# The even head's softmax division moves from GpSimd to VectorE

## What was changed

In the first 24 units, VectorE multiplies an even unit's probabilities by the reciprocals right behind making them. GpSimd's loop over the even units is gone, so `inv_ready` counts odd units only and ScalarE waits for half the count. `link` chains each VectorE instruction to the one before through a semaphore; there are 12 more such links in each layer (148 to 160).

```diff
-DVE_CHAIN = 148
+DVE_CHAIN = 160
...
-        inv_ready = per_layer("inv_ready", SMALL)
+        inv_ready = per_layer("inv_ready", SMALL // 2)
...
-                for u, (kind, h, t) in enumerate(UNITS[:SMALL]):
-                    if u % 2:
-                        continue
-                    wait(pool, inv_ready.sem, inv_ready.at(l, u + 1))
-                    pr = probs[:, u % 4, 0:WIDTH[kind]]
-                    pool.tensor_scalar(pr, pr, rowinv[:, u % 4:u % 4 + 1], None, ALU.mult).then_inc(probs_even.sem, 1)
...
-                        act.wait_ge(inv_ready.sem, inv_ready.at(l, u + 1))
+                        act.wait_ge(inv_ready.sem, inv_ready.at(l, u // 2 + 1))
...
+                        elif u % 2:
+                            dve.reciprocal(rowinv[:, col], rowsum[:, col]).then_inc(inv_ready.sem, 1)
                         else:
-                            dve.reciprocal(rowinv[:, col], rowsum[:, col]).then_inc(inv_ready.sem, 1)
+                            pr = probs[:, u % 4, 0:WIDTH[kind]]
+                            link(dve.reciprocal(rowinv[:, col], rowsum[:, col]))
+                            dve.tensor_scalar(pr, pr, rowinv[:, col], None, ALU.mult).then_inc(probs_even.sem, 1)
```

## The computation

```python
def neighborhood_attention(q, k, v, k_ctx, v_ctx, rpb):
    ...
    s_win = jnp.einsum('brqhd,brkchd->bhrqkc', qg, kb).astype(jnp.float32) * scale + bias
    s_win = jnp.where(in_window[:, None, :], s_win, NEG_INF)
    s_ctx = jnp.einsum('brqhd,bhpd->bhrqp', qg, k_ctx).astype(jnp.float32) * scale
    n_win = kh * GRID_W
    s = jnp.concatenate([s_win.reshape(B, H, rows, GRID_W, n_win), s_ctx], axis=-1)
    p = jax.nn.softmax(s, axis=-1).astype(v.dtype)
    p_win = p[..., :n_win].reshape(B, H, rows, GRID_W, kh, GRID_W)
    o = jnp.einsum('bhrqkc,brkchd->brqhd', p_win, vb) + jnp.einsum('bhrqp,bhpd->brqhd', p[..., n_win:], v_ctx)
    return o.reshape(B, N, H * dh)
```

## Baseline

| engine | busy us | share of the span | instructions |
|---|---|---|---|
| TensorE matmul (PE) | 1126.4 | 93% | 4268 |
| TensorE weight load (PEld) | 601.6 | 50% | 4268 |
| VectorE (DVE) | 517.9 | 43% | 1241 |
| ScalarE (ACT) | 282.5 | 23% | 657 |
| GpSimd (POOL) | 235.1 | 20% | 312 |

### Profiler output for the unedited kernel

The page is one execution under the profiler, slowest core; times in us unless marked ns, Lnnn a source line. Parts: engine busy times, 40 slices in busy tenths (PEclk is TensorE's granted clock), DMA queues, the critical chain, the costliest instruction groups (busy, mean ns, idle before and its releaser), DMA issues.

```text
span 1205.0 us, 13470 instructions
## 1 busy us (share of the span) xinstructions
PE 1126.4 (93%) x4268; PEld 601.6 (50%) x4268; DVE 517.9 (43%) x1241; ACT 282.5 (23%) x657; POOL 235.1 (20%) x312
## 2 busy tenths in 40 slices
PE   4899999899999899999899999989899979999996
PEld 0455767455444444454345576654544434444442
DVE  0225454666236443342361535467623643343326
ACT  0321121566011111111151112145601111111111
POOL 1544100311123200000262610032112230000022
PEclk9799999999999999999999999999999989999998
DMA  9859441785405899999667752178300499999954
GB/s 344 320 136 376 152 177 39 285 351 198 175 0 191 324 371 361 368 370 358 247 261 232 293 201 72 35 267 344 123 18 1 176 333 340 362 379 358 360 180 194
DMA packets 63556, 291.40 MB, mean 242 GB/s; under 512 B 9696, under 2 KB 10848, under 8 KB 47568
## 3 DMA queue, kind: packets, MB, share of 16 engines
q1 hardware_dynamic: 33344, 190.87, 42.8%
q0 software_dynamic: 22960, 79.00, 18.9%
q10 hardware_dynamic: 7200, 20.87, 4.4%
HBM read 240.31 MB, written 56.98 MB: 247 GB/s over the span
## 4 chain that ended last, share of the span: by engine, by line
PE 84%; DMA 5%; DVE 4%; issue 2%; POOL 2%; ACT 1%; SPq 0%; POOLq 0%; ACTq 0%; DVEq 0%; PEldq 0%
PE ps L1601 17%; PE ps L1155 13%; PE ps L1456 11%; PE ps L1620 9%; PE ps L1122 5%; PE ps L1115 4%; PE ps L1390 3%; PE ps L1421 2%; PE ps L1401 2%; PE ps L1070 2%; PE ps L1590 2%; DMA arena<-in_w_ada 2%; PE ps L1653 2%; PE ps L1642 1%; PE ps L1142 1%
## 5 line engine op out<-in xcount | busy, mean ns | idle before, releaser
L1601 PE MATMUL ps<-arena 128*128 128x512 f32 x512 | 227.1, 597 | 3.6 <-DVE arena L2642 3.5
L1601 PEld LDWEIGHTS ps<-arena 128*128 128x128 f32 x512 | 97.5, 191 | 126.6 <-issue 122.0
L1155 PE MATMUL ps<-arena 128*128 128x320 f32 x560 | 156.7, 432 | 0.0
L1456 PE MATMUL ps<-arena 128*128 128x512 f32 x320 | 140.4, 594 | 2.4 <-issue 2.4
L1155 PEld LDWEIGHTS ps<-arena 128*128 128x128 f32 x560 | 105.0, 190 | 42.6 <-issue 1.0
L1620 PE MATMUL ps<-arena 128*128 128x512 f32 x256 | 115.4, 594 | 3.6 <-issue 3.6
L2642 DVE COPY arena<-ps 128x512 f32<-128x512 f32 x32 | 22.1, 692 | 217.8 <-PE ps L1590 217.8
L1456 PEld LDWEIGHTS ps<-arena 128*128 128x128 f32 x320 | 59.5, 190 | 74.7 <-issue 74.7
L1620 PEld LDWEIGHTS ps<-arena 128*128 128x128 f32 x256 | 46.1, 190 | 50.4 <-issue 50.4
L1015 POOL DMA_DIRECT2D arena<-expert_in x28 | 14.9, 533 | 265.5 <-PE ps L1590 265.2
L1956 ACT ACTIVATE arena<-ps 128x256 f32<-128x256 f32 x32 | 12.3, 384 | 189.7 <-PE ps L1601 189.7
(11 more groups left out here) (314 smaller groups left out, 1552.4 us busy)
## 6 DMA issues: line engine op xcount, KB each, us to landing
arena<-in_w SPq DMA_DIRECT2D x96, 1024.0 KB, 9.3
arena<-in_w_ada SPq DMA_DIRECT2D x48, 1024.0 KB, 7.0
expert_in<-arena POOLq DMA_DIRECT2D x2, 8192.0 KB, 31.7
expert_out<-arena ACTq DMA_DIRECT2D x30, 512.0 KB, 8.0
arena<-expert_in POOLq DMA_DIRECT2D x28, 512.0 KB, 10.3
arena<-in_w_t SPq DMA_DIRECT2D x10, 1024.0 KB, 14.6
arena<-in_w_out SPq DMA_DIRECT2D x8, 1024.0 KB, 5.9
arena<-mod_rows POOLq DMA_DIRECT2D x16, 512.0 KB, 9.9
```

The source lines that it names most:

```text
L1155: ins = mm(out[:, 0:HALF], lhs[:, k, :], rhs[:, k, :], start=(first and k == 0), stop=(last and k == 3), skip_group_check=True)
L1456: ins = mm(out[:, n * 512:(n + 1) * 512], yT[:, k, t * P:(t + 1) * P], w[k // 2][:, k % 2, n * 512:(n + 1) * 512], start=(k == 0), stop=(k ...
L1601: ins = mm(out, hsT[b][:, k, :], w[:, k, :], start=(k == 0), stop=(k == KD - 1))
```

## On the chip

Run time stayed within half a per cent, down by 0.47%.

The changed kernel took 1203.39 us (median of 6 runs, 1202.23 to 1204.59) against 1209.77 us for the kernel before in the same session. The ratio is 0.9953, with a 95% interval from 0.9937 to 0.9968. By this ratio it is 5.7 us less, between 3.9 and 7.6; the two medians differ by 6.4 us. A second session gave 0.9962 (0.9946 to 0.9978), 4.6 us less (2.7 to 6.5). The profiled execution took 1202.23 us, its span 1200.5 us.

What follows compares the result with a forecast made beforehand. The prediction took the softmax chain to idle TensorE in the neighbourhood units: 8 us gained at GpSimd waits less 4 us on VectorE's chain, net 4 us with a little lost at modulation matmuls, giving 1206 us, from 1201 to 1211.

Steps and rivals of the forecast that it cites:

- two terms: Neighbourhood units: some 8 us gained at eight places where TensorE waited for GpSimd, 4 us lost on VectorE's chain between them.
- The cause and the places: Even heads' softmax division: TensorE waited for GpSimd 8 times, 9.6 us in all, the ceiling of the direct gain.
- The gain of one place: After the reciprocal at each waiting place: 1.54 us on GpSimd becomes about 0.55 us on VectorE; eight places give some 8 us.
- The cost on VectorE: Other eight wide even units: VectorE is the chain itself, so its added divisions give back about 8 x 0.5 = 4 us.
- the likeliest case: Whole kernel: time within 0.5% of the kernel before, chance 0.7.
- The narrow units: Eight narrow even units: TensorE's own matmuls are the chain there, so VectorE's divisions of 128 columns cost nothing.
- The way to the slower side: VectorE's added 8 us all land on its chain and TensorE waits in each pair, about 1213 us; chance of slower 0.1.
- The length of the division: VectorE's division of 384 columns: between 0.33 and 0.55 us, estimated 0.4 us from 0.553 us over 640 columns.

## Afterwards

### Why the prediction was right in its range and wrong in its two terms

**The main cause.** The kernel became 5.7 us faster (from 1209.8 to 1203.4 us; 4.6 us in a second session) because eight divisions on which TensorE waited moved from GpSimd, where one took 1.25 us with 0.15 us of start, to VectorE, where it takes 0.42 us. (The 5.7 us are by the ratio of the timed runs; the medians differ by 6.4 us.) With these eight alone moved (units 0, 4, 10 and 14 of each layer), the kernel took 1202.3 us, a ratio of 0.9954 against 0.9953 for the full change. (Beside these runs the kernel before took 1208.7 us.) Six of the eight bring the gain; the one of unit 0 in each layer brings none. With the other eight wide even units moved instead, it took 1211.6 us, and TensorE's wait for GpSimd stayed at 9.4 us.

**The cause and the places held.** The forecast read 8 waits and 9.6 us from TensorE's waits for GpSimd, took them as the only source of gain, and placed them where the division is on the chain. The waits are gone, and three of the four places in each layer pay. Its figure of 20.95 us busy out of 22.00 us "late in the stage of layer 1" was read from a window that lies mostly in the latent units behind the stage (824 to 846 us, where the stage ends at 832.7 us); no term of the sum rests on it.

**The gain of one place was mis-sized.** The forecast was 1.54 us less 0.55 us, 1.0 us at each place and 8 us in all. Measured is 0.68 us a place on the mean and 5.4 us in all: the stage from the first neighbourhood scores to the first latent scores fell from 43.6 to 40.9 us a layer with the four places alone. The latency did fall nearly by what was forecast: from the reciprocal to the transposes 0.60 us stand (a division of 0.42 us, 0.03 us ahead and 0.14 us behind it) where 1.54 us stood. What failed is the step from latency to time. Cut into parts by TensorE's modulation matmuls, the stage gained 1.0 us at each of units 4 and 10, as forecast. At unit 14 it gained 0.6 us, for TensorE had waited there for only 0.56 us. At unit 0 it lost 0.27 us: the wait for its division fell from 1.73 to 0.70 us, but TensorE then waited 1.25 us for ScalarE's division of unit 1, whose reciprocal VectorE now makes later. And 0.37 us of the 2.7 is a longer wait for unit 10 (1.51 against 1.18 us) that only layer 1 of the kernel before had; without it the four places bring 2.3 us a layer. A kernel that leaves unit 0 with GpSimd was not run.

**The cost on VectorE was mis-sized, and its reason held only in part.** The forecast took the eight wide units at which TensorE didn't wait as places where VectorE itself is the chain, since one reciprocal was followed at once by the next unit's scores, and charged 8 x 0.5 = 4 us. A row without a gap in the chain doesn't say that there is no slack beside it: VectorE sat idle for 0.7 to 1.8 us ahead of each of four modulation additions in a stage without a dip of TensorE's clock, and the division went into that. With 24 extra multiplications on VectorE and the division left on GpSimd the kernel took 1208.5 us, no change that the timing shows (ratio 0.9996). With GpSimd off the chain VectorE's time does count: the full change takes 41.9 us in the stage where the four places alone take 40.9 us, 1.0 us a layer, 2 us in all. It isn't 0.25 us at each of the four units. By parts, units 6 and 12 cost 0.47 us each, nearly the 0.5 us that the forecast charged, and units 2 and 8 cost nothing that shows.

**The two errors offset each other.** 8 - 4 = 4 us was forecast, of which 1206 us kept 3.4; 5.4 - 2.0 = 3.4 us was measured in the stage without a dip. That the two agree is luck: one term was 2.6 us too high and the other 2 us. The time of 1203.4 us lies within 1201 to 1211, and the likeliest case, within 0.5%, holds at 0.47%, barely: the interval reaches from 0.32 to 0.63%. Some 2 us of the 5.7 (1 us of the second session's 4.6) are not in that sum. Nothing outside of the two stages was shorter in two traces of each kernel. Falls of the clock are a candidate for part of it: the mean granted clock was 0.984 over 46 timed executions of the kernel before and 0.985 over 18 of the changed one. A difference of 0.001 over 1205 us is 2.4 us more at half clock, and a fall of some 3 us takes 1.2 to 1.6 us, so I estimate this at 1 us; but the difference isn't clear of the scatter between executions (0.979 to 0.990). This stays open.

**The narrow units cost nothing, as forecast.** With their division left on GpSimd the kernel took 1204.0 us and the stage was the same as with the full change in layers with a dip of TensorE's clock (43.4 and 43.5 against 43.4 us).

**The way to the slower side didn't come.** It would have had all of VectorE's added time, 8 us, on its chain. VectorE's time grew by 526.0 - 517.9 = 8.1 us, and no more than some 2 us of it showed in the stages, with 0.27 us a layer at unit 0 beside them.

**The length of the division was estimated well.** The forecast of 0.4 us came from an operation over 640 columns that took 0.553 us; 0.42 us was measured. The Trainium skill, page "VectorE: DVE Perf Modes", section "The perf-mode tier table (the rule you actually need)", says that an fp32 multiplication by a scalar with data in SBUF runs at twice the plain rate on VectorE. The same table keeps a maximum along the columns at the plain rate. The trace agrees: the multiplication grows by (0.553 - 0.419) us over 256 columns, 0.52 ns a column, and the maximum by (0.826 - 0.279) us over 512 columns (640 against 128, both read from PSUM), 1.07 ns a column.

### What to carry to other kernels

Moving work from a slow engine to a fast one pays at the places where someone waits for it, and at most about as much as that wait: read each wait by itself, since 9.6 us in 8 waits were 1.73, 1.18, 1.18 to 1.51 and 0.56 us in each layer. Here three of twelve units in a layer carried the whole gain, one lost 0.27 us, and the rest of the move gave 1 us a layer of the stage back. Ask at each place what stands second: the moved work also delays whatever the receiving engine does next, here the reciprocal that ScalarE's division waits for. A busy stretch in the chain of waits is no proof that more work on that engine costs time; look for the idle time ahead of its next wait. It may be free only until the chain's first holder is taken away, so the price of two moves isn't the sum of the prices of each. Compare stages by layers with the same granted clock before a difference of a microsecond is put down to a change.

### What the runs showed of the hardware

GpSimd took 1.25 us for a multiplication by a scalar over 128 x 384 fp32 and 0.60 us over 128 x 128, VectorE 0.42 and 0.29 us. That is three times as long for the wide form and 2.1 times for the narrow one. The Trainium skill, page "Trainium Architecture — The Big Picture", section "The five engines, in one table", says that GpSimd is two times slower than VectorE in streaming elementwise work. The narrow form agrees; for the wide form the trace shows three times, and the measurement decides.

TensorE's granted clock fell from 2.4 to 1.2 GHz for some 3 us in the stage in 8 of the 16 layers traced, beginning 5.9 to 7.3 us after the stage's start. In the two cases shown, TensorE had been busy for 1.06 to 1.29 of each 2 us in the 4 us ahead; in a layer of the changed kernel where the clock stayed up it had been busy for 1.29 and 0.75 of them. The kernel before had the fall in layer 0 and not in layer 1 in both of its traces, the changed one in layer 1 of one trace and in none of the other. It costs 1.2 to 1.6 us, nearly as much as this change brings one stage (1.4 to 1.7 us).

The 24 extra multiplications on VectorE ran mostly ahead of GpSimd's divisions: a wide one began 0.28 to 0.30 us before GpSimd's work and took 0.40 us, so only some 0.1 us of it fell beside the division, and nothing of the narrow ones did. GpSimd's division stood at 1.25 us, and VectorE's maximum over 384 columns took 0.553 us before, 0.554 us with GpSimd idle and 0.553 us with both at work. What two such multiplications do to each other when they run side by side for longer, these runs don't show.
